# A timing model that merges the background instruction lists of a hybrid encoder step, in place of strict alternation

## The chip, the cores and the metric

The kernel runs on all 8 cores of one Trainium2 chip. The metric is the device time in microseconds (us) of the slowest core, from the start of its program to its end. A core has five instruction streams: PE (TensorE), ACT (ScalarE), DVE (VectorE), POOL (GpSimd) and SP (SyncE, which issues most DMAs). Each stream runs its instructions in program order, and the streams wait for each other through semaphores.

## The reference, cut to what matters

One layer of a streaming encoder, run on 4 prompt streams of 4096 positions and on 32 sample streams of 32 positions with 4096 cached ones.

```python
xn   = rms_norm(x, g_pre_mix)
x_lru, gate, c_q, c_kv, k_r = split(xn @ w_in)            # 512 | 512 | 256 | 128 | 32 columns
xc   = causal_conv(x_lru)                                  # depthwise, 4 taps
r, i = sigmoid(xc @ w_a + b_a), sigmoid(xc @ w_i + b_i)
a    = exp(-8 * r * softplus(-lam))
h_t  = a_t * h_{t-1} + sqrt(1 - a_t**2) * (i_t * xc_t)     # a recurrence over time
y_lru = h * gelu(gate)
q_lat, q_rope = ...rms_norm(c_q)...                        # 8 heads, latent width 128, rope width 32
ckv, krope    = rms_norm(c_kv), rope(k_r)                  # one key and value for all heads
o    = softmax(q_lat @ ckv.T + q_rope @ krope.T, causal in chunks of 64) @ ckv
x    = x + rms_norm(concat(y_lru, o @ w_uv) @ w_out)
x    = x + rms_norm(square(relu(rms_norm(x) @ w_up)) @ w_down)
```

## The kernel before

Two cores share one prompt stream. Each core walks all 32 blocks of 128 positions for the keys, values and the recurrence, and owns 16 of the blocks, p = 0 to 15, for the queries, the mixing and the feed-forward part. Afterwards it does four sample streams.

The order of the work is set by program text and two planners, in four rounds (`stile`, 0 to 3) of four owned blocks (`j`, 0 to 3), p = 4·stile + j. What runs for one p is called window p here. Around core 4's clock times, windows 1, 5 and 13 begin at 227, 758 and 1973 us.

- The foreground of window p is the attention of owned block p (`attn`, L840). It has 2·(2p+2) units. A unit is two score matmuls (`qlatT` with `KT`, `qrT` with `krT`), an Exp on ACT into one of three `PT` buffers, a PV matmul, and an addition of `PT` into `Lacc` on DVE. The scores use PSUM banks 1, 6 and 7, the sums banks 2 and 3.
- The background of window p prepares block p+1 (`phaseA_parts`, `front`), and in 11 of the windows it begins with the tail of the block before, `mix_and_prep`. It has the banks 0, 4 and 5. Its parts, in program order:
  - the mix tail, when there is one: 24 matmuls into banks 4 and 5, two Squares, norm, residual `x1` (in the trace `x`), Square, `mix_sb`, 8 transposes into bank 4, and the copy `xn2T` on ACT;
  - two key blocks: `norm_transpose` (Square and scaled copy `xs` of the input `x_in` on ACT, 8 transposes into bank 0, copy `xnT` on DVE), then `kv_block` (8 matmuls of `xnT` with `w_in_bf` into bank 4, norm, rope, two transposes into bank 5, copies into `KT`, `krT`, `V`);
  - `lru`: for four groups of channels (`ct`) the projection, the convolution on DVE (L618 to L620), two Sigmoids `t_r` and `t_i` (L629, L635), and then the recurrence, group by group: Exp of `t_r` (L644), product `t_s` on DVE (L645), Ln and Exp of `t_s` on ACT (L646, L647), product into `t_i` on DVE (L648), the scan `hT` on DVE (L651), and copies of the last state `hstate` and of three columns for the next convolution (L654, L655);
  - `front`: selects the core's own block, `xnT_own` (L1053, L1054) and per group `hsel` from `hT` (L1057 and L1059, two DVE instructions), then the gate (matmuls, gelu by a Sigmoid, `y_lruT`), the queries and at last `qlatT` and `qrT`.

The scores of window p+1 need `qlatT` and `qrT`, the end of the background of window p. After every fourth window there is a feed-forward part (`ffn`) that nothing is merged into.

Instructions are recorded into lists with the names (keys) that they read and write. `sched_merge` (L763) merges foreground and background: it keeps a model of when each engine and each key is free, adds HOP = 0.6 us for a hand-over, and takes the item whose start comes earlier in the model. The parts of the background are first joined to one list by `safe_merge` (L996), part after part. There it takes one item of the list so far, then one of the new part, in turn; an item of the new part has to stand back while an item that is left of the old list still reads or writes what it writes, or writes what it reads:

```python
if ia < len(A):
    out.append(A[ia])
...
if ib < len(B):
    conflict = any(remR[k] > 0 or remW[k] > 0 for k in w_) or any(remW[k] > 0 for k in r_)
    if not conflict or ia >= len(A):
        out.append(B[ib])
```

Block 0 is prepared without a foreground, by the same `safe_merge`.

In the trace, most instructions carry the lines of small helpers: L413 is an ACT activation, L423 a DVE `tensor_tensor`, L419 a `tensor_scalar`, L426 a `scalar_tensor_tensor`, L431 and L432 copies, L399 a matmul, L403 a transpose.

Of the kernel before, what the change touches and what calls it, by code (L numbers as in the profile page):

```python
# [25 lines left out]
LACC_POOL = False  # L26
SAFE_MERGE = True
CROSS_STILE = True


class _Stop(Exception):
# [128 lines left out]
def build_nc():  # L160
# [176 lines left out]
    def BK(b, lo=0, hi=512):  # L337
        return [("bk", b)]
# [419 lines left out]
    ptc = [0]  # L758

    SBANKS = [6, 7, 1]  # L760
    HOP = 0.6

    def sched_merge(F, B):  # L763
        if not B:
            return list(F)
        if not F:
            return list(B)
        eng_free = {}
        wfin, rfin = {}, {}

        def start_of(item, commit):
            ops_ = item if isinstance(item, list) else [item]
            local_free = dict(eng_free) if not commit else eng_free
            lw, lr = (dict(), dict()) if not commit else (wfin, rfin)
            first = None
            for (eng, _f, reads_, writes_, dma_, _g, cost_) in ops_:
                rdy = 0.0
                for k in reads_:
                    if k == "PHASE":
                        continue  # L780
                    v = lw.get(k, wfin.get(k, 0.0)) if not commit else wfin.get(k, 0.0)
                    rdy = max(rdy, v)
                for k in writes_:
                    v1 = lw.get(k, wfin.get(k, 0.0)) if not commit else wfin.get(k, 0.0)
                    v2 = lr.get(k, rfin.get(k, 0.0)) if not commit else rfin.get(k, 0.0)
                    rdy = max(rdy, v1, v2)
                st = max(local_free.get(eng, 0.0), rdy + HOP)
                if first is None:
                    first = st
                if dma_:  # L790
                    local_free[eng] = st + 0.15
                    fin = st + cost_
                else:
                    local_free[eng] = st + cost_
                    fin = st + cost_
                for k in reads_:
                    if k != "PHASE":
                        lr[k] = max(lr.get(k, 0.0), fin)
                for k in writes_:
                    lw[k] = fin  # L800
            return first

        out = []
        i = j = 0
        while i < len(F) or j < len(B):
            if i >= len(F):
                pick = "b"
            elif j >= len(B):
                pick = "f"
            else:  # L810
                sf = start_of(F[i], False)
                sb_ = start_of(B[j], False)
                pick = "f" if sf <= sb_ else "b"
            if pick == "f":
                start_of(F[i], True)
                out.append(F[i])
                i += 1
            else:
                start_of(B[j], True)
                out.append(B[j])  # L820
                j += 1
        return out

    def attn(groups, kblocks, bg=None):
# [41 lines left out]
        fg_list = S.defer  # L866
        S.defer = prev_def
        merged = sched_merge(fg_list, bg if bg else [])
        if bg:
            bg[:] = []  # L870
# [102 lines left out]
    def program():  # L973
# [10 lines left out]
        for stile in range(4):  # L984
            bg = []

            def keysets(item):
                ops_ = item if isinstance(item, list) else [item]
                r_, w_ = set(), set()
                for (_e, _f, reads_, writes_, _d, _g, _c) in ops_:  # L990
                    r_.update(reads_)
                    w_.update(writes_)
                r_.discard("PHASE")
                return r_, w_

            def safe_merge(A, B):  # L996
                if not SAFE_MERGE:
                    return A + B
                from collections import Counter
                remR, remW = Counter(), Counter()  # L1000
                ka = [keysets(a) for a in A]
                kb_ = [keysets(b) for b in B]
                for r_, w_ in ka:
                    remR.update(r_)
                    remW.update(w_)
                out = []
                ia = ib = 0
                while ia < len(A) or ib < len(B):
                    if ia < len(A):
                        out.append(A[ia])  # L1010
                        remR.subtract(ka[ia][0])
                        remW.subtract(ka[ia][1])
                        ia += 1
                    if ib < len(B):
                        r_, w_ = kb_[ib]
# [3 lines that stand above are left out]
                            ib += 1  # L1019
                return out  # L1020
# [43 lines left out]
            for j in range(4):  # L1064
                p = stile * 4 + j
                BS = BSS[j % 2]
                if j == 0:
                    if stile == 0 or not CROSS_STILE:
                        m_ = []
                        for part in phaseA_parts(p, j) + [record(front, p, BS, False)]:  # L1070
                            m_ = safe_merge(m_, part)
                        S.flush(m_, len(m_))
                        scratch_pump(2)
                    else:
                        dma(x1[:, 0, :], xp_own_v[p], R(), W(("x1", 0)))
# [10 lines left out]
                for hh in range(2):  # L1086
                    def fin_p(rv, krv, hh=hh):
# [6 lines left out]
                        O=banks[2 + hh][:, :], L=banks[4 + hh][:, :], kO=BK(2 + hh), kL=BK(4 + hh), fin=fin_p, li=hh))  # L1094
                if j < 3 or (CROSS_STILE and stile < 3):
                    jn = (j + 1) % 4
                    m_ = list(bg)
                    for part in (phaseA_parts(p + 1, jn, load_x1=(j < 3), last_prefetch=(j < 2))
                                 + [record(front, p + 1, BSS[jn % 2], True)]):
                        m_ = safe_merge(m_, part)  # L1100
                    bg[:] = m_
# [235 lines left out]
```

How the kernel before makes its waits and increments, by code:

```python
    def emit(self, eng_name, engine, esems, dsems):  # L137
        maxw = {}
        for o in self.ops[eng_name]:
            for kind, d in o.waits:
                if kind == "dma":
                    key = ("dma",) + d.dsem
                    val = d.dtarget
                    sem = dsems[d.dsem[0]][d.dsem[1]]
                else:
                    key = ("eng", d.eng)
                    val = self.cum[d.eng][d.idx]
                    sem = esems[d.eng]
                if maxw.get(key, 0) >= val:
                    continue
                maxw[key] = val
                engine.wait_ge(sem, val)
            ins = o.fn(engine)
            if o.dma:
                ins.then_inc(dsems[o.dsem[0]][o.dsem[1]], 16)
            elif o.inc:
                ins.then_inc(esems[eng_name], 1)
# [1052 lines left out]
        @block.gpsimd  # L1210
        def _(g):
            S.emit("pool", g, esems, dsems)
            for q in ("pool", "scr"):
                st = S.dma_state[q]
                for i in range(S.n_dma[q]):
                    if st["cnt"][i]:
                        g.wait_ge(dsems[q][i], 16 * st["cnt"][i])
# [1 line left out]
        @block.sync  # L1219
        def _(sp):
            S.emit("sp", sp, esems, dsems)
            st = S.dma_state["sp"]
            for i in range(S.n_dma["sp"]):
                if st["cnt"][i]:
                    sp.wait_ge(dsems["sp"][i], 16 * st["cnt"][i])
```

## Time and profile before

| | us |
|---|---|
| median of the runs | 2860.64 (2859.75 to 2861.53) |
| the profiled execution | 2848.67 |
| its span, on the slowest core (core 4) | 2847.1 |
| spans of the other cores | 2784.5 to 2815.5 |

On core 4, PE is busy for 65% of the span, ACT for 40%, DVE for 39%, POOL for 8%. The busy shares are an average over very different stretches: windows with attention and background, feed-forward parts, the sample streams from about 2500 us on. "PEclk" or "clock" is the TensorE clock that was granted, as a share of full speed: 1 is 2.4 GHz, 0.5 is 1.2 GHz.

### The profile page before, as it was taken

To read this page: it belongs to the slowest core of one execution; us is meant where nothing else is said; L and a number is where in the kernel's file an instruction comes from. 1 tells how busy PE (TensorE), PEld (TensorE's weight loads), DVE (VectorE), ACT (ScalarE), POOL (GpSimd) and SP (SyncE) were. 2 spreads that over 40 slices of the span, in tenths; PEclk is the share of its full clock that TensorE was granted. 3 is DMA by queue.
4 is the path that set the end of the run, shared out by engine and by line. 5 is a ranking of instruction groups with operands and counts; after the bars stand their busy time and mean duration, and the time that the engine had idled before them with its cause. 6 is when DMAs were issued, how large, how long until landed. Compare 5 with 4: busy or idle time off the path is not lost.

```text
span 2847.1 us, 33600 instructions; the slowest of 8 cores (2784.5 to 2847.1 us)
## 1 busy us (share of the span) xinstructions
PE 1855.3 (65%) x7830; PEld 734.5 (26%) x7830; DVE 1098.6 (39%) x2494; ACT 1137.6 (40%) x2505; POOL 214.8 (8%) x304
## 2 busy tenths in 40 slices
PE   2345554795547648875866848694856788828965
PEld 0222222231222223312222323221222213313332
DVE  2444554004555540054555630253655540134420
ACT  1344453213545542034454632156767432033420
POOL 1000000310000004000000004000000004011110
PEclk9856676896666769956565969855877659955555
DMA  7321114542000004310000004310000004366425
GB/s 167 77 55 41 33 30 92 126 133 76 24 19 19 1 18 116 106 70 24 18 0 19 18 6 132 132 38 1 27 0 3 16 0 119 108 41 59 33 67 163
DMA packets 196754, 158.66 MB, mean 56 GB/s; under 512 B 56912, under 2 KB 184400, under 8 KB 196048
## 3 DMA queue, kind: packets, MB, share of 16 engines
q1 hardware_dynamic: 159744, 131.70, 15.6%
q0 software_dynamic: 36816, 24.81, 7.3%
q8 instruction: 69, 1.13, 0.2%
q14 instruction: 125, 1.02, 0.1%
HBM read 169.63 MB, written 28.43 MB: 70 GB/s over the span
## 4 chain that ended last, share of the span: by engine, by line
PE 47%; ACT 15%; DVE 15%; DMA 11%; issue 10%; DVEq 1%; SPq 0%; ACTq 0%; POOL 0%; POOLq 0%
PE bank L399 44%; DMA wup<-wup_bf 4%; ACT L413 3%; PE bank L403 3%; DMA wdn<-wdn_bf 3%; DVE xc L426 2%; ACT t_s L413 2%; ACT PT L413 1%; DVE hT L651 1%; DVE Lacc L423 1%; ACT stat L413 1%; ACT t_i L413 1%; DVE t_s L423 1%; ACT Lacc L413 1%; ACT t_r L413 1%
## 5 line engine op out<-in xcount | busy, mean ns | idle before, releaser
L413 ACT ACTIVATE PT<-bank 128x512 bf16<-128x512 f32 (+1 forms) x676 | 371.4, 554 | 344.0 <-PE bank L399 175.2
L423 DVE TENSOR_TENSOR Lacc<-Lacc,PT 128x512 f32<-128x512 f32 (+1 forms) x640 | 397.5, 635 | 281.3 <-ACT PT L413 252.9
L399 PE MATMUL bank<-qlatT,KT 128*128 128x512 bf16 (+1 forms) x672 | 320.4, 477 | 63.1 <-DVE stat L370 60.1
L399 PE MATMUL bank<-PT,V 128*128 128x512 bf16 (+1 forms) x672 | 311.5, 469 | 40.4 <-ACT PT L413 38.7
L399 PE MATMUL bank<-xn2T,wup 128*128 128x512 bf16 (+1 forms) x1280 | 268.6, 374 | 70.5 <-DMA wup<-wup_bf 48.5
L399 PE MATMUL bank<-qrT,krT 32*128 32x512 bf16 (+1 forms) x672 | 310.2, 462 | 0.4 <-DVE qrT L432 0.4
L399 PE MATMUL bank<-wdn,hid 128*128 128x512 bf16 x1088 | 261.3, 396 | 32.2 <-DMA wdn<-wdn_bf 22.3
L432 DVE COPY ff_sb<-bank 128x512 f32<-128x512 f32 x34 | 21.2, 683 | 615.8 <-ACT ff_sb L413 615.8
L399 PE MATMUL bank<-xnT_own,w_in_bf 128*128 128x128 bf16 x544 | 63.2, 311 | 206.8 <-ACT g_b L431 178.6
L423 POOL TENSOR_TENSOR hid<-rl 128x512 bf16<-128x512 f32 (+1 forms) x160 | 145.6, 911 | 544.3 <-ACT rl L413 544.0
L413 ACT ACTIVATE rl<-bank 128x512 f32<-128x512 f32 (+1 forms) x160 | 85.3, 533 | 252.0 <-PE bank L399 234.7
L399 PEld LDWEIGHTS bank<-xn2T,wup 128*128 128x128 bf16 x1280 | 124.4, 108 | 213.8 <-issue 111.6
L399 PEld LDWEIGHTS bank<-qrT,krT 32*128 32x128 bf16 x672 | 63.5, 95 | 381.1 <-issue 380.3
L399 PEld LDWEIGHTS bank<-wdn,hid 128*128 128x128 bf16 x1088 | 105.3, 100 | 186.9 <-issue 79.4
L413 ACT ACT_TABLE_LOAD x109 | 139.8, 1283 | 10.0 <-DVE g_a L423 3.9
L432 POOL COPY xl_p<-xl_p 128x3 f32<-128x3 f32 x64 | 17.9, 279 | 1660.1 <-DVE xc L426 1660.1
L413 ACT ACTIVATE ff_sb<-bank 128x512 f32<-128x512 f32 x34 | 19.8, 597 | 277.0 <-PE bank L399 277.0
L399 PE MATMUL bank<-xc_bf,Wa_bd 128*128 128x256 bf16 (+1 forms) x68 | 23.4, 344 | 151.1 <-ACT t_i L413 137.6
L399 PE MATMUL bank<-xnT,w_in_bf 128*128 128x256 bf16 (+1 forms) x544 | 96.2, 349 | 32.7 <-DVE rtmp L423 26.4
L399 PEld LDWEIGHTS bank<-xnT_own,w_in_bf 128*128 128x128 bf16 x544 | 55.7, 145 | 217.7 <-issue 217.7
L399 PEld LDWEIGHTS bank<-PT,V 128*128 128x128 bf16 x672 | 70.1, 105 | 149.7 <-issue 145.1
L426 DVE SCALAR_TENSOR_TENSOR xc<-xl_p,vecs,xc 128x256 f32<-128x256 f32 x192 | 92.9, 484 | 19.6 <-DVE xc L426 0.5
(171 smaller groups left out, 2198.9 us busy)
## 6 DMA issues: line engine op xcount, KB each, us to landing
wup<-wup_bf SPq DMA_DIRECT2D x80, 512.0 KB, 4.1
wdn<-wdn_bf SPq DMA_DIRECT2D x80, 512.0 KB, 3.4
x_in<-xp_all SPq DMA_DIRECT2D x32, 512.0 KB, 3.8
x<-xp_own SPq DMA_DIRECT2D x16, 512.0 KB, 4.4
wup_bf<-w_up POOLq DMA_DIRECT2D x8, 1024.0 KB, 9.0
wdn_bf<-w_down POOLq DMA_DIRECT2D x8, 1024.0 KB, 9.0
y_own<-ff_sb SPq DMA_DIRECT2D x16, 512.0 KB, 2.7
stg_in<-w_in SPq DMA_DIRECT2D x8, 720.0 KB, 5.8
```

What stands on the lines that cost most here:

```text
L399: return S.op("pe", lambda e: e.matmul(out_ap, lhsT, rhs, start=start, stop=stop), reads=reads, writes=writes, atom=atom, cost=max(0.06, f ...
L403: return S.op("pe", lambda e: e.transpose(out_ap, in_ap, ident_ap), reads=reads, writes=writes, cost=0.13)
L413: return S.op("act", lambda e: e.activation(out_ap, in_ap, func, **kw), reads=reads, writes=writes, cost=0.25 + fsz(out_ap) / 1400.0)
L423: return S.op(eng, lambda e: e.tensor_tensor(out_ap, in0, in1, op), reads=reads, writes=writes, cost=ecost(eng, out_ap))
L426: return S.op("dve", lambda e: e.scalar_tensor_tensor(out_ap, in0, scalar, in1, op0, op1), reads=reads, writes=writes, cost=ecost("dve", o ...
L432: return S.op(eng, lambda e: e.tensor_copy(out_ap, in_ap), reads=reads, writes=writes, cost=ecost(eng, out_ap))
L651: S.op("dve", lambda e, ct=ct: e.tensor_tensor_scan(hT[:, ct, 0:nreal], t_r[:, ct, 0:nreal], t_i[:, ct, 0:nreal], hstate[:, ct:ct + 1], AL ...
```

## The change

`safe_merge` no longer alternates. It calls `sched_merge` with a new argument, `constrained=True`: the item of the new part stands back under the same rule on keys as before, and otherwise the item whose start comes earlier in the timing model is taken. HOP becomes 0.8 us, for this use and for the merge of foreground and background. No instruction is added or taken away on any engine.

```diff
+TIMED_MERGE = True
...
-    HOP = 0.6
-
-    def sched_merge(F, B):
+    HOP = 0.8
+
+    def sched_merge(F, B, constrained=False):
...
+        kF = [ksets(a) for a in F] if constrained else None
+        kB = [ksets(b) for b in B] if constrained else None
+        if constrained:
+            for r_, w_ in kF:
+                remR.update(r_)
+                remW.update(w_)
...
-                sf = start_of(F[i], False)
-                sb_ = start_of(B[j], False)
-                pick = "f" if sf <= sb_ else "b"
+                ok = True
+                if constrained:
+                    r_, w_ = kB[j]
+                    ok = not (any(remR[k] > 0 or remW[k] > 0 for k in w_) or any(remW[k] > 0 for k in r_))
+                if not ok:
+                    pick = "f"
+                else:
+                    sf = start_of(F[i], False)
+                    sb_ = start_of(B[j], False)
+                    pick = "f" if sf <= sb_ else "b"
...
+                if TIMED_MERGE:
+                    return sched_merge(A, B, constrained=True)
```

The order that comes out differs in three places that matter below. In the rows, the lines of the kernel after are one higher than before, and numbers at the end of a name are those of a buffer.

The first place is DVE, in the recurrence of the first prepared block of window 0; the same piece stands in every preparation. The row with the output `hT` is the scan, and `t_i<-t_i,t_s` of the next group is what the next scan needs. Before:

```order
L651 SCALAR_TENSOR_TENSOR hT<-t_r,hstate,t_i 128x256
L419 TENSOR_SCALAR hsel<-hT,sel 128x128
L432 COPY hstate<-hT 128x1
L426 SCALAR_TENSOR_TENSOR hsel<-hT,sel,hsel 128x128
L423 TENSOR_TENSOR t_s<-t_r 128x256
L423 TENSOR_TENSOR t_i<-t_i,t_s 128x256
```

After:

```order
L652 SCALAR_TENSOR_TENSOR hT<-t_r,hstate,t_i 128x256
L433 COPY hstate<-hT 128x1
L424 TENSOR_TENSOR t_s<-t_r 128x256
L420 TENSOR_SCALAR hsel<-hT,sel 128x128
L427 SCALAR_TENSOR_TENSOR hsel<-hT,sel,hsel 128x128
L424 TENSOR_TENSOR t_i<-t_i,t_s 128x256
```

Both `hsel` instructions have moved from between the scan and the next `t_s` to behind that `t_s`. Over the whole kernel, 96 of them stand in such a gap before (two in each of three gaps of 16 preparations), and none after.

The second place is ACT in window 13, where the Sigmoids `t_r` and `t_i` meet the Exps of the foreground (`PT`). Before:

```order
L413 ACTIVATE t_r<-bank,vecs 128x256
L413 ACTIVATE PT_114<-bank 128x512
L413 ACTIVATE t_i<-bank,vecs 128x256
L413 ACTIVATE PT_112<-bank 128x512
L413 ACTIVATE t_r<-bank,vecs 128x256
L413 ACTIVATE PT_113<-bank 128x512
L413 ACTIVATE t_i<-bank,vecs 128x256
L413 ACTIVATE PT_114<-bank 128x512
L413 ACTIVATE t_r<-bank,vecs 128x256
L413 ACTIVATE t_i<-bank,vecs 128x256
L413 ACTIVATE t_r<-t_r,sp_62 128x256
```

After:

```order
L414 ACTIVATE t_i<-bank,vecs 128x256
L414 ACTIVATE PT_112<-bank 128x512
L414 ACTIVATE t_r<-bank,vecs 128x256
L414 ACTIVATE PT_113<-bank 128x512
L414 ACTIVATE t_i<-bank,vecs 128x256
L414 ACTIVATE PT_114<-bank 128x512
L414 ACTIVATE t_r<-bank,vecs 128x256
L414 ACTIVATE t_i<-bank,vecs 128x256
L414 ACTIVATE t_r<-bank,vecs 128x256
L414 ACTIVATE t_i<-bank,vecs 128x256
L414 ACTIVATE t_r<-t_r,sp_62 128x256
```

One Exp of the foreground fewer stands between the last Sigmoids. Over the kernel, ACT changes between Sigmoid and Exp, Ln or the like 103 times after and 109 times before; window 12 has 16 in place of 18, window 13 has 12 in place of 16, and every other stretch has as many as before.

The third place is ACT in window 1, where the mix tail (`mix_sb`, `x_75` is `x1`) meets the norm of the second key block (`xs`, `x_in_88`). Before:

```order
L413 ACTIVATE PT_112<-bank 128x512
L413 ACTIVATE PT_113<-bank 128x512
L413 ACTIVATE mix_sb,stat<-x_75 128x1024
L413 ACTIVATE PT_114<-bank 128x512
L413 ACTIVATE stat<-stat,epscol 128x1
L413 ACTIVATE xs,stat<-x_in_88 128x1024
L413 ACTIVATE stat<-stat 128x1
L413 ACTIVATE stat<-stat,epscol 128x1
L413 ACTIVATE stat<-stat 128x1
L413 ACTIVATE xs<-x_in_88,stat 128x1024
L431 COPY xn2T<-bank 128x8x128
```

After:

```order
L414 ACTIVATE PT_113<-bank 128x512
L414 ACTIVATE PT_114<-bank 128x512
L414 ACTIVATE xs,stat<-x_in_88 128x1024
L414 ACTIVATE stat<-stat,epscol 128x1
L414 ACTIVATE stat<-stat 128x1
L414 ACTIVATE mix_sb,stat<-x_75 128x1024
L414 ACTIVATE xs<-x_in_88,stat 128x1024
L414 ACTIVATE stat<-stat,epscol 128x1
L414 ACTIVATE stat<-stat 128x1
L432 COPY xn2T<-bank 128x8x128
```

The second block's norm has moved ahead of the mix tail's Square, and the tail's Square, norm and copy `xn2T` stand later. The same holds for the first block's norm, a few rows above, and for the other ten windows with a mix tail.

## Rows read from the trace of the kernel before

**Rows 1.** Page, part 4: shares of the chain that ended last.

```profile
PE 47%; ACT 15%; DVE 15%; DMA 11%; issue 10%; DVEq 1%; SPq 0%; ACTq 0%; POOL 0%; POOLq 0%
```

**Rows 2.** Busy time of stretches of windows 5 and 15.

```profile
core 4: us, PE busy (x) PEld busy (x) DVE busy (x) ACT busy (x) POOL busy (x), PEclk, DMA share, GB/s
760.00:797.00 37.00, 31.49 (x136) 10.26 (x134) 22.32 (x37) 24.66 (x53) 0.00 (x0) 0.98 0.06 16
797.00:852.00 55.00, 19.54 (x121) 12.75 (x120) 27.95 (x86) 22.78 (x58) 0.85 (x4) 0.55 0.08 24
2260.00:2328.00 68.00, 68.00 (x138) 10.44 (x136) 30.46 (x44) 26.86 (x45) 0.00 (x0) 0.50 0.00 1
```

**Rows 3.** Timeline, DVE, window 13: start us, us, instruction [idle before <-releaser].

```profile
2074.52 0.75 DVE L651 TENSOR_TENSOR_SCAN hT<-t_r,hstate,t_i 128x256 f32<-128x256 f32 x1
2075.38 0.29 DVE L419 TENSOR_SCALAR hsel<-hT,sel 128x128 f32<-128x128 f32 x1
2075.58 0.15 DVE L432 COPY hstate<-hT 128x1 f32<-128x1 f32 x1
2075.77 0.35 DVE L426 SCALAR_TENSOR_TENSOR hsel<-hT,sel,hsel 128x128 f32<-128x128 f32 x1
2076.04 0.42 DVE L423 TENSOR_TENSOR t_s<-t_r 128x256 f32<-128x256 f32 x1
2077.67 0.43 DVE L423 TENSOR_TENSOR t_i<-t_i,t_s 128x256 f32<-128x256 f32 x1 [1.21 <-ACT t_s L413]
2078.20 0.75 DVE L651 TENSOR_TENSOR_SCAN hT<-t_r,hstate,t_i 128x256 f32<-128x256 f32 x1
```

**Rows 4.** Chain that ended last, piece in window 5: start us, us, what.

```profile
829.55 0.76 DVE hT L651
...
830.41 0.29 DVE hsel L419
830.70 0.06 DVE hstate L432
...
830.81 0.06 DVE hsel L426
...
831.07 0.43 DVE t_s L423
```

**Rows 5.** Instructions on hsel: duration ns min/median/max, first and last start us.

```profile
L419 DVE TENSOR_SCALAR hsel<-hT,sel x64: 285/286/289, 130.0 to 2211.9; 128x128 f32<-128x128 f32 x64
L426 DVE SCALAR_TENSOR_TENSOR hsel<-hT,sel,hsel x64: 350/352/353, 130.4 to 2212.3; 128x128 f32<-128x128 f32 x64
```

**Rows 6.** Page, part 5: the loads of ACT tables.

```profile
L413 ACT ACT_TABLE_LOAD x109 | 139.8, 1283 | 10.0 <-DVE g_a L423 3.9
```

**Rows 7.** Timeline, ACT, Sigmoids and Exps in window 13.

```profile
2045.64 1.28 ACT L413 ACT_TABLE_LOAD   x1
2046.94 0.47 ACT L413 ACTIVATE t_r<-bank,vecs 128x256 f32<-128x256 f32 x1
2047.43 1.28 ACT L413 ACT_TABLE_LOAD   x1
2048.72 0.60 ACT L413 ACTIVATE PT<-bank 128x512 bf16<-128x512 f32 x1
```

**Rows 8.** Timeline, ACT, mix tail of window 1.

```profile
243.73 1.06 ACT L413 ACTIVATE mix_sb<-x 128x1024 bf16<-128x1024 f32 x1 [0.54 <-DVE x L423]
...
250.39 1.01 ACT L431 COPY xn2T<-bank 128x1024 bf16<-128x1024 bf16 x1 [1.89 <-PE bank L403]
```

**Rows 9.** Timeline, PE, key block of window 1, transposes of window 5.

```profile
251.55 1.23 PE L399 MATMUL bank<-w_in_bf,xnT 128*128 128x160 bf16 x8 [1.14 <-ACT xn2T L431]
...
772.06 0.27 PE L403 MATMUL bank<-ident_bf,xs 128*128 128x128 bf16 x2 [0.58 <-ACT xs L413]
```

**Rows 10.** Span and clock of the slowest and the fastest core.

```profile
core 4: 2847.1 us, clock 0.714
core 5: 2784.5 us, clock 0.733
```

More of the change, by code:

```diff
@@ L769, in sched_merge, with ksets @@
         wfin, rfin = {}, {}
+        from collections import Counter
+        remR, remW = Counter(), Counter()
+        def ksets(item):
+            ops_ = item if isinstance(item, list) else [item]
+            r_, w_ = set(), set()
+            for o_ in ops_:
+                r_.update(o_[2])
+                w_.update(o_[3])
+            r_.discard("PHASE")
+            return r_, w_
+        kF = [ksets(a) for a in F] if constrained else None
[4 more added lines that the diff above has]
+                remW.update(w_)
         def start_of(item, commit):
@@ L816, in sched_merge @@
                 out.append(F[i])
+                if constrained:
+                    remR.subtract(kF[i][0])
+                    remW.subtract(kF[i][1])
                 i += 1
```

## The prediction, made before the changed kernel ran

> **What bounds the kernel now.** I read the shares of the chain of waits first. PE holds 47% of it, but ACT and DVE hold 15% each [rows 1]: in part of the time the end is set by short dependent instructions, and there an order can matter. The busy time by stretch says where. Window 5 has two halves. From 760 to 797 us its attention runs, PE is busy for 31.49 of 37 us at a clock of 0.98. From 797 to 852 us only background is left, and no engine is busy for more than 27.95 of 55 us [rows 2]. The next window's scores wait for the last instruction of this second half. So background that moves ahead of its end is worth its full time there, and what only moves about under the attention is worth little.
>
> The costliest dependent stretch in the second half is the recurrence. In the timeline a group of channels takes from the scan at 2074.52 to the next scan at 2078.20, 3.68 us [rows 3]. The two `hsel` instructions stand between the scan and the next `t_s`, and the chain of waits goes through both of them: 830.41 and 830.81 are pieces of it [rows 4]. In all windows, and in the preparation at the start, the order has the recurrence behind the last foreground unit, before and after.
>
> **Part 1, the recurrence.** The change puts both `hsel` instructions behind the next `t_s`. From one start to the next on DVE, the `tensor_scalar` holds the engine 2075.58 − 2075.38 = 0.20 us and the `scalar_tensor_tensor` 2076.04 − 2075.77 = 0.27 us; each overlaps the end of its own 0.29 and 0.35 us with what follows [rows 3]. The sum is 0.47 us. Their new place is under the Ln and Exp of `t_s`: DVE is idle for 1.21 us there, until the ACT result releases `t_i` [rows 3], so 0.47 us fit twice and the cost there is nothing. Were that room filled by something else, the saving would be given back. The scan to the next `t_s` should fall from 2076.04 − 2074.52 = 1.52 us to 1.05 us. What is late next is the same chain, scan, copy of `hstate`, `t_s`, Ln, Exp, `t_i`; the Exp of `t_r` for the next group runs on ACT in the meantime and isn't later than now.
>
> There are 16 preparations with 3 such gaps each, 48. All 64 pairs of `hsel` have the same durations, 285 to 289 and 350 to 353 ns [rows 5], so I use the one price: 48 × 0.47 = 22.6 us. The last pair of a preparation stays on the way to `y_lruT` and saves nothing. Bounds: 0, if what follows waits for something else anyway, and 48 × (0.29 + 0.35) = 30.7 us, the full durations.
>
> **Part 2, loads of ACT tables.** Where a Sigmoid stands between Exps, ACT loads a table each way: 1.28 us, `t_r`, 1.28 us, `PT` [rows 7], 109 loads with a mean of 1283 ns in all [rows 6]. The new order has 103. All six fewer fall into windows 12 and 13, into a stretch where each Exp of the foreground and each Sigmoid is held up by the load ahead of it: 6 × 1.283 = 7.7 us. The bounds are 0, if PE is late there anyway, and 7.7 us.
>
> The Trainium skill, "ScalarE: Activation LUTs", section "Table sets: the hidden batching unit", says to batch activations by the table set that they need, and puts a load at about 2.7 us. By that figure the estimate would be 16 us; the trace has 1283 ns, and I go by the trace. The rule also speaks against the change: a model that knows starts and hand-overs but no loads of tables has no reason to batch, and in most windows the number of loads stays as it is.
>
> **Part 3, the mix tail.** In 11 windows the norms of the two key blocks move ahead of pieces of the mix tail on ACT. The tail's Square (1.06 us) and so its copy `xn2T` (1.01 us) come later [rows 8]. The copy matters because it frees bank 4: in window 1 the first key block's 8 matmuls at 251.55 wait 1.14 us for it [rows 9]. That the wait grows is the price of the change. In the order, one Square of the norm and two Exps of the foreground slip in front of the tail's Square. With 1.06 us for a Square [rows 8], and 0.60 us for an Exp [rows 7], I estimate 1.06 + 2 × 0.60 = 2.3 us. Behind the matmuls are queued the other transposes on PE, the projections and the convolution, and in the end `qlatT`.
>
> I take 2.3 us in windows 1 and 2, whose foregrounds have 8 and 12 units and end before the tail does. In the nine others the foreground is long enough to hide part of it, and I take 0.6 us, the size of the wait that PE now has for `xs`, 0.58 us [rows 9]. That is 2 × 2.3 + 9 × 0.6 = 10.0 us. Bounds: −0.58 × 11 = −6.4 us, if the norms, now earlier, only take such waits away. At the other end are 11 × 2.3 = 25.3 us. To these comes what is left behind the last foreground unit: in windows 5, 6, 8 and 10 it is 65 instructions more in sum, 14 to 18 each, mostly matmuls of key blocks and projections. The second half of window 5 has 121 + 86 + 58 + 4 = 269 instructions of PE, DVE, ACT and POOL in 55 us [rows 2], 0.20 us each, so 65 cost at most 13 us. Most of them are matmuls in a row that run in much less than that, and part of their time is in the 10.0 us already. The upper bound is 38 us.
>
> **Parts at nothing.** HOP of 0.8 us moves single background instructions against the units of the foreground; each lands under work of PE that is there anyway. On SP, the load of the next `x_in` changes places with that of `x1`, and one `ckv_p` store with a load of `tabr`; all are issued well ahead of their use, and if that cover went it would be one issue in a window. POOL keeps its order. The feed-forward parts and sample streams have no merge and stay as they are.
>
> **The sum.** −22.6 − 7.7 + 10.0 = −20.3 us on the profiled execution of 2848.67 us, which gives 2828.4, a ratio of 0.9929. The median of the runs, 2860.64, stands 12 us above the profiled one; the same ratio gives 2840.
>
> **Rivals.**
>
> *The recurrence gives nothing back to the end.* Each window's second half also holds the gate, the queries, and matmuls at a clock of 0.55 [rows 2]. If the groups follow each other sooner but the gate or the queries then wait for ACT or PE, the 22.6 us are lost and −7.7 + 10.0 = +2.3 us are left: 2863. For it speaks that PE is slow there; against it that the gate's last product needs `hsel`, so that it stands behind the recurrence, and that the chain passes through `hsel` [rows 4].
>
> *Slower: the mix tail holds bank 4.* The mechanism is part 3 alone, at a higher price: the key block's matmuls wait for the copy `xn2T`, and with them the whole second half. It decides from −30.3 + 11·x = 0, x = 2.75 us in each window with a tail. At 5 us each, more than the estimate of 2.3 us by about two more copies and Squares, it is 55 − 30.3 = +24.7 us, 2885. For it speaks the wait of 1.14 us that is there already [rows 9]; against it that in the long windows PE has attention to run meanwhile.
>
> *The clock moves more than the order.* The eight cores run the same program, and their spans differ by 2847.1 − 2784.5 = 62.6 us, with clocks of 0.714 and 0.733 [rows 10]. In window 15 PE was busy for all of 68 us and the clock was 0.50 [rows 2], half of what it was in window 5 under attention. A new order shifts where such stretches fall. If the slowest core gets back half of the difference, 31 us, the profiled time would be 2848.67 − 20.3 − 31 = 2797, and the median 2809; lost instead, 2871.
>
> The Trainium skill, "TensorE: Matmul & The Clock Gate", Part 1, says that the clock goes to 2.4 GHz when PE is kept busy and falls to 1.2 GHz after idling. By that rule alone a shorter idle second half would help the next attention. The stretch of 68 us disagrees: PE was fully busy there and yet at the lower level. So I give this rival no direction that I can work out.
>
> That the change doesn't do what it says is excluded by the order, which has 96 `hsel` instructions in the gaps before and none after.
>
> **How the numbers follow.** Forecast 0.58, 2840. Recurrence without gain 0.14, 2863. Mix tail 0.10, 2885. Clock 0.18, twice as often down (2809) as up (2871). The forecast's own bounds run from −30.7 − 7.7 − 6.4 = −44.8 us to +38 us, 2816 to 2899 on the median; the far ends of several terms together are unlikely. I let the range go from 2808, the clock's gain, to 2868, which takes in the lost recurrence and half of the way from the forecast to the mix tail's case and beyond. A change of 2%, 57 us, is about what a measurement of this kernel can tell from no change; that is below 2803 or above 2918. Only a large shift of the clock reaches below, 0.08. Only a mix tail at twice the price of the rival, or the clock, reaches above, 0.05. That leaves 0.87 for within 2%.
>
> **What would show it.** Part 1 is right if the scan to the next `t_s` takes about 1.05 us, `hsel` stands under the wait for `t_i`, and the scans follow each other by 3.2 us in place of 3.68. It is wrong if that spacing falls and the next window's first scores come no earlier. Part 2 is right with 103 loads. Part 3 is right if the wait of the key block's matmuls for `xn2T` in window 1 is about 3.4 us in place of 1.14, and wrong if `xn2T` comes no later. The forecast as a whole is wrong if windows lengthen or shorten where the clock differs and the order does not.

## The result, and the profile after

| | kernel before | kernel after |
|---|---|---|
| median of the runs, us | 2860.64 (10 runs, 2832.82 to 2876.47) | 2895.37 (11 runs, 2881.68 to 2931.25) |
| ratio, 95% interval | | 1.013, 1.0087 to 1.0173 |
| profiled execution, us | 2848.67 | 2904.26 |

The medians take in all executions; the ratios, here and below, compare those in the faster of the two states that executions of this kernel fall into.

The change makes the kernel slower by 1.3%, 35 us. The forecast was 2840 us and the range ended at 2868 us. The rival on the slower side was not the mix tail at bank 4 that I had worked out, but a piece of the one on the clock.

First the spans and clocks of the cores after, beside [rows 10]:

```profile
core 1: 2902.7 us, clock 0.699
core 7: 2833.7 us, clock 0.715
```

Every core lost clock; before, the slowest core had 0.714 and the fastest 0.733. The order did what it says. Here is DVE in the recurrence of window 13 after (timeline, core 4: start, duration, instruction, idle before), beside [rows 3]:

```profile
2106.21 0.75 DVE L652 TENSOR_TENSOR_SCAN hT<-t_r,hstate,t_i 128x256 f32<-128x256 f32 x1
2107.07 0.15 DVE L433 COPY hstate<-hT 128x1 f32<-128x1 f32 x1
2107.17 0.43 DVE L424 TENSOR_TENSOR t_s<-t_r 128x256 f32<-128x256 f32 x1
2107.51 0.28 DVE L420 TENSOR_SCALAR hsel<-hT,sel 128x128 f32<-128x128 f32 x1
2107.90 0.35 DVE L427 SCALAR_TENSOR_TENSOR hsel<-hT,sel,hsel 128x128 f32<-128x128 f32 x1
2108.81 0.43 DVE L424 TENSOR_TENSOR t_i<-t_i,t_s 128x256 f32<-128x256 f32 x1 [0.56 <-ACT t_s L414]
2109.34 0.75 DVE L652 TENSOR_TENSOR_SCAN hT<-t_r,hstate,t_i 128x256 f32<-128x256 f32 x1
```

The scan to the next `t_s` takes 0.96 us in place of 1.52, the scans follow each other by 3.13 us in place of 3.68, and `hsel` stands under the wait for `t_i`. Over all cores the medians are the same: 0.96 for 1.52 us and 3.12 for 3.68 us. From the page of after, the table loads, beside [rows 6]:

```profile
L414 ACT ACT_TABLE_LOAD x103 | 132.1, 1283 | 10.7 <-DVE g_a L424 4.0
```

So the shorter spacing and the fewer loads of the prediction are there. To find the loss I cut each window in two on all eight cores: the attention, from its first to its last Exp, and the background that is left, up to the next window's first Exp or the feed-forward part. (Where exactly that last cut is made moves the sums of background, here and below, by 2 to 5 us.) As a mean over the cores, and against before, the attention of all 16 windows and the sample streams grew by 60.5 us in sum, and the background left by 3.8 us; setup and feed-forward make up the rest of 71 us. The attention, in us:

| window | before | after |
|---|---|---|
| 7 | 41.3 | 49.9 |
| 8 | 50.8 | 58.7 |
| 9 | 49.1 | 59.1 |
| 10 | 57.0 | 63.4 |
| 11 | 58.9 | 73.5 |
| 12 | 90.7 | 94.8 |
| 13 | 88.1 | 95.2 |

Window 9 shows what happens. Busy times of its pieces, core 1, before the change (PEclk is the third figure from the right):

```profile
1338.00:1350.70 12.70, 12.00 (x52) 4.01 (x52) 5.25 (x10) 7.30 (x19) 0.00 (x0) 1.00 0.17 46
1350.70:1354.00 3.30, 2.21 (x10) 0.63 (x9) 3.21 (x7) 3.30 (x9) 0.00 (x0) 1.00 0.00 0
1354.00:1377.00 23.00, 21.34 (x101) 6.79 (x100) 19.22 (x37) 16.17 (x36) 0.00 (x0) 1.00 0.02 4
```

The same view of the same core after the change:

```profile
1354.00:1368.00 14.00, 14.00 (x62) 4.41 (x60) 7.79 (x13) 10.22 (x24) 0.00 (x0) 1.00 0.13 41
1368.00:1372.00 4.00, 1.96 (x8) 0.46 (x7) 2.87 (x6) 3.65 (x8) 0.00 (x0) 0.92 0.00 0
1372.00:1395.00 23.00, 23.00 (x65) 5.75 (x65) 11.85 (x17) 9.69 (x19) 0.00 (x0) 0.50 0.00 1
1395.00:1414.00 19.00, 19.00 (x47) 4.16 (x47) 11.29 (x32) 7.40 (x17) 0.00 (x0) 0.50 0.04 9
```

Both start at a clock of 1.00, 2.4 GHz. After the change a stretch of 4 us follows in which PE does only 1.96 us of work, and from then on, for 42 us, the granted clock is 0.50 although PE is busy without a gap. Matmuls per 23 us: 65 in place of 101. How long the low clock lasts differs from core to core. On core 1 it lasts 44.4 us; on core 4, in the same window of the same execution, it comes back after 20.5 us, with PE as busy:

```profile
1382.00:1402.00 20.00, 20.00 (x59) 5.38 (x59) 9.31 (x13) 8.56 (x15) 0.00 (x0) 0.50 0.00 1
1403.00:1418.00 15.00, 14.17 (x65) 4.73 (x64) 12.88 (x35) 8.94 (x21) 0.00 (x0) 1.00 0.05 12
```

What stood in the 4 us ahead of the fall? PE's timeline there, core 1, after:

```profile
1368.31 0.39 PE L400 MATMUL bank<-PT,V 128*128 128x512 bf16 x1
1368.53 0.38 PE L400 MATMUL bank<-qlatT,KT 128*128 128x512 bf16 x1
1368.85 0.38 PE L400 MATMUL bank<-qrT,krT 32*128 32x512 bf16 x1
1371.27 0.22 PE L404 MATMUL bank<-ident_bf,xs 128*128 128x128 bf16 x1 [2.04 <-ACT stat L414]
1371.33 0.57 PE L400 MATMUL bank<-PT,V 128*128 128x512 bf16 x1
```

And ACT's, same core and time:

```profile
1367.78 0.21 ACT L414 ACTIVATE stat<-stat 128x1 f32<-128x1 f32 x1
1368.35 1.06 ACT L414 ACTIVATE mix_sb<-x 128x1024 bf16<-128x1024 f32 x1 [0.36 <-DVE x L424]
...
1369.40 0.58 ACT L414 ACTIVATE PT<-bank 128x512 bf16<-128x512 f32 x1
1369.88 1.14 ACT L414 ACTIVATE xs<-x_in,stat 128x1024 bf16<-128x1024 f32 x1
```

A transpose of `xs` is at the head of PE's queue and waits 2.04 us. Behind it stands a PV matmul, whose Exp ends at 1369.40 + 0.58 = 1369.98; from there on nothing holds it but the queue. The transpose needs the scaled copy `xs`, which ends at 1369.88 + 1.14 = 1371.02 (the profile names the short ACT instruction behind it). And the copy comes late because the mix tail's Square and the Exp stand ahead of it on ACT, and the Square itself waits 0.36 us for the residual sum on DVE. So the first part of the stop is one that the kernel before has too, the Square ahead of an Exp; the second, about 1 us, is the copy `xs`. That is the third place shown in the change. The longest stop at this place before the change, core 1:

```profile
1350.71 0.23 PE L403 MATMUL bank<-ident_bf,xs 128*128 128x128 bf16 x1
1352.02 0.38 PE L399 MATMUL bank<-PT,V 128*128 128x512 bf16 x1 [1.09 <-ACT PT L413]
```

I call it a fall where, inside an attention and ahead of its last 2 us, the record of a core's granted clock goes to 0.50. I count in windows 5, 6, 7, 9, 10 and 11 on eight cores, 48 places. (Windows 4, 8 and 12 begin at 0.50 behind a feed-forward part, and 13 to 15 fall on all cores before and after. Windows 0 to 3 are short; of them, window 3 has a fall on no core before and on all eight after.) Before, each of the 48 has a wait of 0.90 or 1.09 us, and 13 have a fall: 12 at that wait, and one, in window 7 on core 5, behind a wait of 0.57 us on `xs`. After, each of the 48 has a wait of 2.04 or 2.23 us on `xs`, and all 48 have a fall at it, 38 behind the wait and 10 already during it. The low time in these windows sums to 47.8 us a core before, and 167.9 us after. Their attention grows by 42.7 us in sum, between 1.1 us in window 6 and 14.6 us in window 11. In windows 8, 12 and 13 the clock is low for longer as well, 52.0, 78.2 and 61.0 us in place of 32.6, 64.4 and 37.2; what makes the difference there I didn't follow.

### The profile page after: what moved, and what is told of

It reads as the page before. It is cut to its first block, busy times and chain, and to the rows that moved or that the text cites. A ratio compares the mean times of both kernels' runs of the same rounds, so it can differ in the third digit from the quotient of the medians.

```text
span 2902.7 us, 33704 instructions; the slowest of 8 cores (2833.7 to 2902.7 us)
## 1 busy us (share of the span) xinstructions
PE 1911.7 (66%) x7830; PEld 746.0 (26%) x7830; DVE 1107.2 (38%) x2494; ACT 1140.4 (39%) x2499; POOL 217.4 (7%) x304
## 4 chain that ended last, share of the span: by engine, by line
PE 48%; DVE 15%; ACT 14%; DMA 12%; issue 10%; DVEq 1%; SPq 0%; ACTq 0%; POOL 0%; POOLq 0%
PE bank L400 44%; DMA wup<-wup_bf 5%; PE bank L404 4%; DMA wdn<-wdn_bf 4%; ACT L414 3%; DVE xc L427 2%; ACT t_s L414 2%; DVE hT L652 2%; ACT stat L414 1%; ACT PT L414 1%; ACT t_i L414 1%; ACT xs L414 1%; DVE t_s L424 1%; ACT t_r L414 1%; DVE t_i L424 1%
## 5 line engine op out<-in xcount | busy, mean ns | idle before, releaser
L400 PE MATMUL bank<-qlatT,KT 128*128 128x512 bf16 (+1 forms) x672 | 340.7, 507 | 64.4 <-DVE stat L371 61.2
L400 PE MATMUL bank<-PT,V 128*128 128x512 bf16 (+1 forms) x672 | 334.0, 502 | 24.8 <-ACT PT L414 24.4
L400 PE MATMUL bank<-qrT,krT 32*128 32x512 bf16 (+1 forms) x672 | 327.7, 488 | 0.4 <-DVE qrT L433 0.4
L404 PE MATMUL bank<-ident_bf,xs 128*128 128x128 bf16 x264 | 62.5, 267 | 71.8 <-ACT xs L414 44.7
```

Of the source, the lines that this page charges most:

```text
L400: return S.op("pe", lambda e: e.matmul(out_ap, lhsT, rhs, start=start, stop=stop), reads=reads, writes=writes, atom=atom, cost=max(0.06, f ...
L404: return S.op("pe", lambda e: e.transpose(out_ap, in_ap, ident_ap), reads=reads, writes=writes, cost=0.13)
```

## The experiments

The theory, called theory 1 in the expectations: the stop of PE on `xs` brings the clock down, and the low clock is the loss. The rivals: HOP = 0.8 us or more background beside the attention makes the attention slower as such; the early norms and the late mix tail cost the windows by themselves; falls come whatever stands there. Falls are counted in the 48 places above; ratios are against the kernel before.

**The transposes together.** On the kernel after, in the merged list of a window:

```diff
+    def group_tr(lst):
+        out, held = [], []
+        for it in lst:
+            if isinstance(it, tuple) and it[0] == "pe" and "xs" in it[2]:
+                held.append(it)
+                if len(held) == 8:
+                    out.extend(held); held = []
+            else:
+                out.append(it)
+        return out
...
-        S.flush(merged, len(merged))
+        S.flush(group_tr(merged), len(merged))
```

> The kernel after, with one thing moved: the eight transposes of a block's norm (xs into bank 0) stand together on PE, where the eighth stood. ACT and DVE keep their order. Theory 1: the loss is PE standing still for 2.04 us in the attention, with a transpose of xs at the head of its queue, and the granted clock falling to 0.50 behind that stop. Then the wait on xs goes from about 2 us to under 0.5 us in windows 5, 6, 7, 9, 10 and 11, the clock of windows 7, 9, 10 and 11 is about 1.0 again on most cores, and their attention takes about 39, 47, 52 and 59 us as before the change in place of 50, 59, 63 and 73 us: about 45 us less than the kernel after, near 2850 us. Theory 2 (the attention is slower because more background work runs beside it, or because of HOP = 0.8): all that work is still there, the time stays within 10 us of 2895 us.

Measured: 2845.24 us, ratio 0.9948 (0.9913 to 0.9984), 50 us less than the kernel after. There are 32 falls in place of 48. The attention of windows 7, 9, 10 and 11 is 41.9, 53.3, 61.6 and 64.0 us, between before and after, so the clock came back on some cores only; the expected "about 1.0 on most cores" holds for window 9 on three of eight. The longest stop is now 0.89 us, the same on all cores, with one of 0.80 us close behind it, and some fall there and some don't. Window 9, PE timeline and busy time, core 0:

```profile
1335.77 0.38 PE L400 MATMUL bank<-PT,V 128*128 128x512 bf16 x1 [0.89 <-ACT PT L414]
...
1337.47 0.38 PE L400 MATMUL bank<-PT,V 128*128 128x512 bf16 x1 [0.80 <-ACT stat L414]
...
1320.00:1366.00 46.00, 42.42 (x190) 13.70 (x191) 34.02 (x67) 32.21 (x71) 0.00 (x0) 1.00 0.08 18
```

Core 3, same window and run:

```profile
1347.73 0.38 PE L400 MATMUL bank<-PT,V 128*128 128x512 bf16 x1 [0.89 <-ACT PT L414]
...
1332.00:1395.00 63.00, 61.28 (x191) 16.49 (x189) 34.49 (x66) 32.09 (x69) 0.00 (x0) 0.65 0.10 29
```

One order, the same stops, 46 us on one core and 63 us on the other.

**Timing model for lru and front alone.**

```diff
-                        m_ = safe_merge(m_, part)
+                        m_ = safe_merge(m_, part, timed=(k >= len(parts) - 2))
```

> The kernel after, but the parts of the background up to the second key block are joined in turn, as before the change; only lru and front are joined by the timing model, and HOP stays 0.8. Theory 1: mix tail and norms are in the order of before, the waits on xs in the attention are about 1 us and the clock stays up; the recurrence keeps its shorter spacing (3.12 us in place of 3.68 us), worth about 15 x 1.8 = 27 us. So some 25 to 35 us under the kernel before: about 2830 us. Theory 2 with HOP as the cause: the attention of windows 7 to 11 stays at 50 to 73 us, the time at 2880 us or more. If the recurrence is worth nothing: about 2860 us.

Measured: 2843.89 us, ratio 0.9934 (0.9892 to 0.9975). The expected 2830 us lies 14 us lower. In the profiled run the background left is 28.2 us shorter than before, as expected, and the attention 7.0 us longer, with 19 falls: 11 at waits of 0.90 to 1.10 us, six at waits of 0.80 us and two at waits of 0.57 us. HOP stayed at 0.8, so HOP isn't the cause.

**HOP alone, both ways.** The kernel after with 0.6, and the kernel before with 0.8.

```diff
-    HOP = 0.8
+    HOP = 0.6
```

> The kernel after with HOP = 0.6 us as before. In its order the mix tail's Square still stands ahead of the scaled copy xs. Theory 1: the waits of about 2 us on xs stay, and so does the low clock behind them: 2885 to 2905 us. Rival (HOP = 0.8 packs the background worse against the attention): back to 2860 us or below.

Measured: 2903.58 us, ratio 1.0165 (1.008 to 1.025), 48 falls in 48.

> The kernel before with HOP = 0.8 us and nothing else. Theory 1: no wait on xs, the recurrence as before: 2855 to 2870 us. Rival on HOP: 2885 us or more. Against the run with the timing model for lru and front only (2844 us), the difference is what the recurrence and the table loads give: 27 us by the theory.

Measured: 2867.19 us, ratio 1.0032 (0.9967 to 1.0096), 18 falls. Neither run shows HOP as a loss or a gain beyond its interval. Against the version with lru and front alone the background left is 31.3 us longer.

**A stop put into the kernel before.** The first try, with one and two products on POOL for which a PV matmul waits:

```diff
+                if n == 20:
+                    for _ in range(2):
+                        out.append(("pool", lambda e: e.tensor_tensor(wup[1]..., gpostmix..., gpostmix..., ALU.mult),
+                                    ["PHASE", "gpostmix", it[2][1]], [("wup", 1)], False, None, 0.0))
+                    it = (it[0], it[1], it[2] + [("wup", 1)]) + tuple(it[3:])
```

> The kernel before, with one stop of PE of about 2 us added in the attention of windows 7, 9, 10 and 11: two products on POOL (0.91 us each in the profile) of a weight buffer that is not in use, which start when the 20th unit's PT is there and for which its PV matmul waits. Theory 1: behind the stop the granted clock falls to 0.50 for 20 us or more, and the attention of these windows grows by 8 to 20 us each, 40 to 60 us in all: about 2910 us. Rival (the stop costs what it lasts, and the fall of the clock had another cause): 4 x 2 = 8 us, about 2869 us.

> The same with one product on POOL, a stop of about 1 us. In the kernel before, waits of 0.90 to 1.09 us stand in these windows with no fall of the clock behind them. Theory 1, with the length of the stop as what matters: 4 x 1 = 4 us, about 2865 us, clock as before. If any added stop lowers the clock: 40 us or more, as with two products.

Measured: 2869.50 us, ratio 1.0023 (0.9992 to 1.0054), with two products, and 2885.48 us, 1.0096 (1.0067 to 1.0125), with one. Both say little. (The products take 1.04 us in the trace at this shape; 0.91 us is a mean over two shapes. And the waits of 0.90 and 1.09 us do have falls in the kernel before, 5 in these four windows, which the second expectation overlooks.) ACT was ahead of PE, so most of the added time was hidden: two products made a stop of 2.00 us in window 11 and of 1.43 us in window 7, none in windows 9 and 10; one product made none over 0.8 us, and the falls of that run stand at the waits of 0.90 and 1.09 us that were there already. Where the stop was made, 2.00 us brought the clock down on 3 cores of 8, and 1.43 us on all 4 cores that hadn't fallen earlier. In the profile of the run with one product, those old waits have 16 falls in the four windows in place of 5; why they have more there stays open. The second try ties the products to the last score matmul ahead of the PV, and stands at the 16th unit in place of the 20th:

```diff
-                if n == 20:
+                if n == 16:
...
-                                    ["PHASE", "gpostmix", it[2][1]], ...
+                                    ["PHASE", "gpostmix", bank], ...
```

> The kernel before with a stop of PE of about 2 us in windows 7, 9, 10 and 11, at the PV matmul of the 16th unit, some 17 us after the window's start, where the kernel after has its wait on xs. The two products on POOL start only when the last score matmul ahead of that PV is done, so no lead of PE can hide them. (The first try of this, with two products tied to PT, gave a stop of 2.00 us in window 11, of 1.43 us in window 7 and none in windows 9 and 10.) Theory 1: with the stop the clock falls on nearly every core in these four windows, their low time goes from the 0 to 13 us of before to 20 to 35 us, and their attention grows by 10 us or so each: about 2895 us. Rival (a stop costs what it lasts, and the clock falls or not whatever stands there): 4 x 2 = 8 us, about 2870 us, with falls on 1 to 3 cores of 8 in a window.

Measured: 2892.92 us, ratio 1.0134 (1.0054 to 1.0214), as slow as the change makes it, within the interval. Windows 7, 9, 10 and 11 have 32 falls on 32, 6 before; 17 of them stand at the added stop, 15 at the old waits ahead of it. Their attention grows by 7.6, 10.5, 9.2 and 8.8 us for stops of 1.94 to 2.97 us. Part of that is luck: the stops can't have made the 15 falls ahead of them, where the kernel before has 6 in all. So the cores have to be told apart. On those where the clock was still up at the added stop, it fell on every one, and their attention is 9.6, 13.2, 13.6 and 6.7 us longer than on the cores of the kernel before that have no fall, three to five times the stop. PE's timeline and busy time around the stop, window 9, core 0:

```profile
1361.05 0.58 PE L399 MATMUL bank<-PT,V 128*128 128x512 bf16 x1 [2.97 <-POOL wup L835]
...
1339.00:1358.00 19.00, 16.78 (x73) 5.09 (x72) 13.74 (x22) 14.00 (x31) 0.00 (x0) 1.00 0.10 31
1361.00:1376.00 15.00, 14.73 (x41) 3.89 (x42) 7.50 (x15) 6.21 (x13) 0.00 (x0) 0.50 0.00 1
```

**Taking the stops down.** If stops of 0.9 us and more can cost so much, the kernel before is paying too. In window 8 before, ACT waits at the head of its queue for a load that the planner counts as 2.5 us, and PE waits behind it (ACT and PE timeline, core 1):

```profile
1236.23 1.06 ACT L413 ACTIVATE xs<-x_in 128x1024 bf16<-128x1024 f32 x1 [4.44 <-DMA x_in<-xp_all]
...
1238.01 0.59 PE L399 MATMUL bank<-PT,V 128*128 128x512 bf16 x1 [2.84 <-ACT PT L413]
```

So I edited for fewer stops, on the version with lru and front alone:

```diff
-            dma(xt[:], src_rows, R(), W(kx))
+            dma(xt[:], src_rows, R(), W(kx), cost=9.0)
...
-        act(xs[:], xt[:], AF.Square, ...)
+        for h in range(2):
+            act(xs[:, h * 512:(h + 1) * 512], xt[:, h * 512:(h + 1) * 512], AF.Square, ...)
...
-        S.flush(merged, len(merged))
+        merged = group_tr(group_tr(merged, "xs"), "mix_sb")
+        S.flush(merged, len(merged))
```

> Beyond the change: the kernel with the timing model for lru and front only, and with the stops of PE in the attention taken down. The Squares and copies of 128x1024 on ACT (xs and the mix tail's) are made in two halves, so that an Exp can go between; the eight transposes of xs and of mix_sb stand together; the planner takes 9.0 us in place of 2.5 us for an input load that is not issued ahead, and 1.5 us more for the residual sum. Theory 1, taken further (any stop of about 1 us or more can bring the clock down for 15 us and more): falls in windows 5 to 11 become rare, windows 4, 8, 12 and 15 (33, 51, 91 and 98 us of attention) gain too, window 15 most, to about 63 us: 2760 to 2800 us. Rival (below 1.1 us the length of a stop doesn't matter, the low clock comes back elsewhere): 2835 to 2850 us, as without these edits.

Measured: 2753.57 us, ratio 0.9658 (0.9558 to 0.9758). This kernel doesn't compute the reference: as the next expectation says, keys and values of another block go in. Its time is no evidence by itself.

> The kernel of the run without stops, with one dependency mended: there a transpose of one half of xs could be moved behind the next block's Square, which overwrites that half, so keys and values of another block went in; here every transpose depends on both halves. The work is the same. Theory 1: as there, 2753 us within 15 us, no low clock in windows 7, 11 and 15.

Measured: 2743.73 us, ratio 0.9583 (0.9537 to 0.9629): faster than both kernels. There are 6 falls in 48 places, and the attention is 105 us shorter in sum than before, 72 us of it in windows 12 to 15. Window 15 shows it best. Its attention takes 61.5 us on every core, in place of 98 us; core 4, beside [rows 2]:

```profile
2136.00:2197.00 61.00, 59.04 (x217) 15.61 (x221) 45.92 (x70) 40.99 (x78) 0.00 (x0) 1.00 0.00 1
```

The same work, and a clock of 1.00 throughout, where the kernel before had 0.50 over 68 us of busy PE.

> The same without the halves: Squares and copies of 128x1024 in one instruction again, transposes together and the planner's two costs kept. Theory 1, if the ACT instructions of 1.05 us or more between the Exps make the stops: stops of 0.9 us and more come back at 13 to 15 us after a window's start, window 15 is low again on part of the cores, and 20 to 60 us of the gain are lost: 2780 to 2820 us. If the planner's costs alone do it (no wait for the input load and the residual sum at the head of ACT's queue): 2750 to 2770 us.

Measured: 2749.43 us, ratio 0.9614 (0.9575 to 0.9652), 16 falls. The halves aren't needed for it; the planner's costs and the grouped transposes do it. The time is that of the second expectation, which named the costs alone; which of the two does more wasn't tried. The stops of the first expectation do come back, 1.22 to 1.26 us long with most of the 16 falls at them, but cost nothing that shows in the time: beside the run with halves the attention is 45 us longer and the background left 39 us shorter. So a shorter attention is in part only work that has moved out of it. Beside the version with lru and front alone the background left is the same within 4 us, and the attention 67 us shorter, 57 us of it in windows 12 to 15: that is what fewer stops give.

> The kernel after, timing model for all parts, with the same edits against stops as the mended run. Theory 1: what made the change slower was its stops of 2.04 us and not the model as such; without them it is within 20 us of the mended run, so below 2775 us and some 120 us below the kernel after. Rival (the early norms and late mix tail cost the windows by themselves): background stretches some 30 us longer in sum, as between the kernel after and the one with lru and front alone: 2785 us or more.

Measured: 2749.82 us, ratio 0.9601 (0.9547 to 0.9654), 2 falls, 146 us below the kernel after. With the stops gone, the change's order in all parts is level with the one for lru and front alone. In the profiled runs it has 19.6 us more of background left and 7.6 us less of attention, some 12 us in sum for the early norms and the late mix tail, which the timed runs can't separate from nothing.

> The edits against stops on the kernel before (parts joined in turn, HOP = 0.8 us): what the timing model for the parts is worth once the stops are gone. Theory 1: the recurrence has its long spacing again, 3.68 us in place of 3.12 us, so 25 to 30 us slower than the mended run at 2744 us: about 2770 us. If the change's order is worth nothing without stops: 2744 us.

Measured: 2760.17 us, ratio 0.9689 (0.9600 to 0.9778). Against the mended run, 0.9583 (0.9537 to 0.9629), the ratios differ by 1.1%, about 30 us, but the two ran on different chips and their intervals touch. The profiles say the same more clearly: the background left is 27.9 us longer and the attention differs by 1.0 us.

## Why the prediction was wrong

**Part 1, the recurrence: right.** 48 gaps × 0.55 us = 26.4 us, where the prediction had 22.6 us; `t_s` follows `hstate` by 0.10 us, closer than the pitch I took. It shows as 28.2, 31.3 and 27.9 us of background in three pairs of profiles that differ in how lru and front are joined, so the rival in which the gate or the queries take it back is not borne out. In the kernel after itself the gain doesn't show: its background left is 3.8 us longer than before, so 32 us longer than with lru and front alone. What the timing model does to the other parts took it back.

**Part 2, table loads: right in the count**, 103, and not separable in time: windows 12 and 13 are dominated by the clock.

**Part 3, the mix tail: wrong, and this is the step that failed.** The prediction put the price of the moved Square on the copy `xn2T` and bank 4, 2.3 us in windows 1 and 2, and expected the matmuls' wait in window 1 to grow to 3.4 us. PE's timeline of window 1 after, core 4, beside [rows 9]:

```profile
251.13 1.23 PE L400 MATMUL bank<-w_in_bf,xnT 128*128 128x160 bf16 x8 [1.25 <-ACT xn2T L432]
```

It is 1.25 us in place of 1.14. The rival built on bank 4 came near the measured time with its 2885 us, but not by its mechanism. The other end of that term was the error: the sum has no stop on `xs` in the attention. The wait of PE for `xs`, 0.58 us in [rows 9], comes in as a size for the nine long windows, and in the lower bound as something that can only go away, "if the norms, now earlier, only take such waits away". In windows 5 and 9 that wait, of the first key block, did go away. But the first transpose of the second block, which had waited for less than 0.25 us there, now waits 2.04 us (in window 3 2.57 us in place of 1.21). Both the norm's transposes and its copy had moved ahead, but on PE the transposes moved past the PV matmul, while on ACT the Square slipped between the norm's statistics and its copy. The order of both queues was there to read. I had counted who stands ahead of whom on ACT and hadn't laid PE's queue beside it. So a stop that brings the clock down stood in the sum at nothing, and the six windows in which I count the falls have 42.7 us more of attention.

The term of part 3 was also too small on the background: 10.0 us in the sum, where the kernel after leaves 32 us more behind the attention than the version that keeps the old order of these parts, near the upper bound of 38 us. What that costs by itself isn't shown, since work that is left for later no longer runs beside the attention.

**The clock: the rival named the right thing, gave it no direction, and took "up" for the less likely one.** "So I give this rival no direction that I can work out" was wrong, since the trace of before held it. All 13 falls of before stand at a wait of PE, 12 of them at one of 0.90 or 1.09 us, on some of the cores. That a longer wait would bring the clock down on more of them was a guess that the trace allowed. I read clocks by stretches of 30 us and more, and never asked what PE did just ahead of a fall. The 0.50 over 68 us in window 15 was read as a level that comes and goes by itself, but on all eight cores of the kernel before it begins at a wait of 1.24 us or within 2 us of its end. Core 4:

```profile
2246.88 0.26 PE L403 MATMUL bank<-ident_bf,mix_sb 128*128 128x128 bf16 x1 [1.24 <-DVE mix_sb L426]
```

The Trainium skill, "TensorE: Matmul & The Clock Gate", Part 1, says that the clock falls after idling and comes back when PE is kept busy. These runs agree with the fall. They show the return too, but late: behind the stop in window 9 PE was busy at 0.50 for 20.5 us on core 4 and for 44.4 us on core 1 before the clock came back.

**Shown and not shown.** Shown: the stop on `xs` in the kernel after comes with a fall every time, taking it down gives 50 us back, HOP has no part in it that the runs can tell from noise, and stops of 2 to 3 us put into the kernel before at the 16th unit bring the clock down on every core where it was up and cost several times their length. Not settled: why a stop of 2.00 us in another place of window 11 brought the clock down on 3 cores of 8 only; what decides on which core a stop of 0.9 us does, or one of 0.57 us; and why the clock came back after 20.5 us on one core and after more than 44 us on another.

## What to carry to other kernels

A short wait on a PE that is otherwise full isn't worth its own length: here a wait of 2.04 or 2.23 us in place of 0.90 or 1.09 us cost 6 to 15 us in each of windows 7, 9, 10 and 11, since the clock stayed at half speed long after the wait was over. In windows 5 and 6 it cost 1 to 2 us. So when an order of instructions changes, lay the queue of PE beside the queue of the engine that feeds it, and look for an instruction that moved ahead on PE while what it needs did not. And look at a fall of the clock with the 3 us ahead of it, on every core, before taking the clock for chance.

## What the runs showed of the hardware that was not expected

- A stop of PE of 2.04 or 2.23 us, in the middle of full work on all eight cores, came with a granted clock of 0.50 in 48 of 48 places, in 10 of them before the stop was over; waits of 0.90 and 1.09 us in 12 of 48; a wait of 0.89 us with one of 0.80 us close behind it in 32 of 48.
- Once down, the clock stayed there with PE busy throughout: 44.4 us in window 9 of the kernel after on core 1, 20.5 us on core 4, and 68 us and more in window 15 of the kernel before.
- Where no such stop stood, eight cores ran 61.5 us of attention in window 15 at 1.00 throughout. The kernel before with the edits against stops, and HOP at 0.8, was 3.1% faster (ratio 0.9689).
- In the profile of the mended run, and in no other here, the granted clock of cores 4 to 7 was recorded at 0.81 for some stretches, the longest 127 and 137 us on cores 6 and 7 from 2238 us on, behind window 15.
